# Encoder layer with attention and Hyena convolution on one core: the sum of the two halves of the imaginary products of the long items moves from VectorE to GpSimd

## The chip, the core and the metric

The kernel runs on one core of a Trainium2 chip. Five engines work beside each other on their own instruction streams: TensorE (PE in the profile, its weight loads PEld), VectorE (DVE), ScalarE (ACT), GpSimd (POOL) and SyncE (SP, which issues most DMA transfers). They meet through semaphores. The metric is the device time of one execution in microseconds (us); less is better. It is told as the median of several runs.

## The reference

A layer is applied to two sequences, a prompt of 1024 tokens and a sample of 512, each of width 1024. After a norm, one projection feeds three groups of windowed attention and an order-2 Hyena operator; gates, two branch projections and an output projection follow. What matters here is the Hyena operator's long convolution, done twice per sequence:

```python
def _long_conv(z, h_fwd, h_bwd, skip):
    length = z.shape[1]
    c = z.shape[-1]
    kcirc = jnp.concatenate([h_fwd, jnp.zeros((1, c), jnp.float32), h_bwd[:0:-1]], axis=0)
    zf = z.astype(jnp.float32)
    spec = jnp.fft.rfft(zf, n=2 * length, axis=1) * jnp.fft.rfft(kcirc, axis=0)[None]
    y = jnp.fft.irfft(spec, n=2 * length, axis=1)[:, :length]
    return y + zf * skip.astype(jnp.float32)
...
    zz = hx1.astype(f32) * _long_conv(hv, filt[:, 0, 0], filt[:, 0, 1], skip[0])
    zz = hx2.astype(f32) * _long_conv(zz, filt[:, 1, 0], filt[:, 1, 1], skip[1])
```

## The kernel before, in words

One program holds the whole layer: norm and the first projection with the filters of the convolution, then six half-groups of attention, then the Hyena convolutions, then gates, branches and output. The convolutions are the list `ITEMS`: eight long items (the prompt, 256 channels at a time, two convolutions each) and four wide ones (the sample). The change touches the long items only. They are counted here from item 0 to item 7.

The transform is done by matrix products against tables. One long item goes through these steps; every engine has its own loop over the items, in an order that is written out by hand, so nothing is scheduled at run time:

- TensorE, for item i, in this order: the signal's spectrum in four pairs of PSUM banks, `Z0` to `Z3` (L1464), with filter spectra `K0` to `K3` between them (L1471, in the order K0 Z0 K1 K2 Z1 K3 Z2 Z3); transposes of the next item's signal (L1544); the inverse transform of frequency blocks x = 0 and 1 (`inverse(i, (0, 1))`, L1526); filter spectra of the next item (L1471, 54 matmuls); the inverse of blocks x = 2 and 3 (L1526). Each block x has two halves, h = 0 and h = 1, and block x needs pair p = x of the product below: it waits on the semaphore `f_y`.
- VectorE, for item i: `product_long(i, p)` for the pairs p = 0 to 3, which multiplies the spectrum of the signal (read from PSUM) by that of the filter (in SBUF); two instructions of 128x1024 make the real products `pr`, two more the imaginary products `pi` (L2256; for p = 0 four of half that size, L2253 and L2254, take the place of the last two); then, before the change, one instruction adds the two halves of `pi` (L2266). Then comes `time_butterfly(i + 1)`, which combines the next item's transposed signal, six instructions that read and write SBUF alone (L2055, L2056 of 128x1024 and L2059 to L2062 of 128x512); then `recombine(i, 0)` and `recombine(i, 1)` after the inverse transform (L2329 to L2349).
- GpSimd, for item i: `combine_long(i, p)` for p = 0 to 3: add the two halves of `pr` (L1191), then two instructions of 128x512 that join it with `pi` (L1195, L1196); the second increments `f_y`. After items 2, 3, 6 and 7 it also issues the DMA that stores the result (L1231).
- ScalarE copies the spectra, transposes and inverse results out of PSUM (L1846 for the inverse).

`pr` and `pi` have two buffers each (pair p uses number p % 2). VectorE may overwrite `pr` once GpSimd's L1191 of two pairs earlier is done (`f_r`), and `pi` once L1196 of two pairs earlier is done (`f_y`). `recombine(i, 0)` needs half h = 0 of all four blocks, so of block 3 also. `bank_free4` to `bank_free7` tell that VectorE has read a bank of Z to the end, which here also means that the product is there; banks 4 and 5 are those of even pairs (real, imaginary), 6 and 7 those of odd pairs.

Of the kernel before, what the change touches and what calls it, by code (L numbers as in the profile page):

```python
# [21 lines left out]
ALU = mybir.AluOpType  # L22
# [38 lines left out]
FQ = 256  # L61
# [187 lines left out]
def build(nc, ins, cst, y_p, y_s):  # L249
# [9 lines left out]
    with ExitStack() as ctx:  # L259
        def sem(name):  # L260
            return ctx.enter_context(nc.semaphore(name))
# [8 lines left out]
        def part(n, at=None):  # L270
            if at is not None:
                top[0] = at
            a = top[0]
            top[0] += n
            assert top[0] <= ARENA, (top[0], ARENA)
            return mem[:, a:a + n]
# [106 lines left out]
        pq = [part(8 * FQ) for _ in range(2)] + pq_late  # L383
# [60 lines left out]
        S = {n: sem(n) for n in names}  # L444
# [118 lines left out]
        def take(n):  # L563
            return [place(next(turns) % 4) for _ in range(n)]
# [7 lines left out]
        tt, uk, uz, ui = [take(NTILE // 2)], [dict(enumerate(take(K0_UNITS)))], [], []  # L572
# [92 lines left out]
        def fbank(u):  # L665
            return u[0]

        def wait_ready(eng, u):
            eng.wait_ge(bank_ready[u[0]], u[1] + 1)

        def wait_free(eng, u):
            eng.wait_ge(bank_free[u[0]], u[1] + 1)
# [418 lines left out]
        def _(pool):  # L1091
# [92 lines left out]
            def combine_long(i, p):  # L1184

                g = PR0[i] + p
                pr, pi = pq[p % 2], pq[2 + p % 2]
                y = yf[:, 2 * p:2 * p + 2, :].rearrange("p b (a c) -> p b a c", a=2)
                part_ = pi[:, 0:4 * FQ].rearrange("p (b a c) -> p b a c", b=2, a=2)
                wait_free(pool, uz[i][2 * p])  # L1190
                nc.gpsimd.tensor_tensor(yf[:, 2 * p:2 * p + 2, :].rearrange("p b c -> p (b c)"), pr[:, 0:4 * FQ], pr[:, 4 * FQ:8 * FQ],  # L1191
                                        ALU.add).then_inc(S["f_r"], 1)
                pool.wait_ge(S["f_r"], g + 1)
                pool.wait_ge(S["f_im"], g + 1)
                nc.gpsimd.tensor_tensor(y[:, :, 0, :], y[:, :, 0, :], part_[:, :, 1, :], ALU.subtract)  # L1195
                nc.gpsimd.tensor_tensor(y[:, :, 1, :], y[:, :, 1, :], part_[:, :, 0, :], ALU.add).then_inc(S["f_y"], 1)  # L1196
# [15 lines left out]
            for i in range(NI):  # L1212
                for p in range(4):
                    if wide(i):
                        combine_wide(i, 2 * p)
                        combine_wide(i, 2 * p + 1)
                    else:
                        combine_long(i, p)
                s, q, o = ITEMS[i]
                if i + 1 == NI:  # L1220
                    w_allmax(pool, PREPARED)
                    w_allmax(pool, PREPARED + 1)
                if o == 1:
                    pool.wait_ge(S["f_post"], 2 * (i + 1))
                    if i + 1 == NI:
                        for sl in range(3):
                            pool.wait_ge(ot_out[sl], 16 * ot_count(6 * NT - 1))
                        load_og(0)
                        load_og(1)
                    c, nch = chans(i)  # L1230
                    pool.dma_start(hy_d[c:c + nch, :, TOK0[s]:TOK0[s] + LENS[s]].rearrange("c p t -> p c t"),  # L1231
                                   zc_of(i)).then_inc(hy_out[q % 2], 16)
# [721 lines left out]
        def _(dve):  # L1954
            steps = [0]

            def chain(op):

                op.then_inc(S["dve_steps"], 1)
                steps[0] += 1  # L1960

            def settle():
                dve.wait_ge(S["dve_steps"], steps[0])
# [274 lines left out]
            def product_long(i, p):  # L2238

                ur, um = uz[i][2 * p], uz[i][2 * p + 1]  # L2240
                g = PR0[i] + p
                for u, out, done, part_ in ((ur, pq[p % 2], "f_r", 0), (um, pq[2 + p % 2], "f_y", 1)):
                    wait_ready(dve, u)
                    if g >= 2:
                        dve.wait_ge(S[done], g - 1)
                    for b in range(2):
                        z = ps[:, fbank(u), FQ * b:FQ * b + FQ]
                        o = out[:, 4 * FQ * b:4 * FQ * b + 4 * FQ].rearrange("p (k a c) -> p k a c", k=2, a=2)
                        k = kf[:, p, b:b + 2, :, :]
                        if part_ == 1 and p == 0:  # L2250
                            zz = z.unsqueeze(1).to_broadcast([P, 2, FQ])
                            kl = kfl[:, FQ * b:FQ * b + 2 * FQ].rearrange("p (k c) -> p k c", k=2)
                            chain(dve.tensor_tensor(o[:, :, 0, :], zz, kl, ALU.mult))  # L2253
                            op = dve.tensor_tensor(o[:, :, 1, :], zz, k[:, :, 1, :], ALU.mult)  # L2254
                        else:
                            op = dve.tensor_tensor(o.rearrange("p k a c -> p (k a) c"),  # L2256
                                                   z.unsqueeze(1).to_broadcast([P, 4, FQ]),
                                                   k.rearrange("p k a c -> p (k a) c"), ALU.mult)
                        if b == 0:
                            chain(op)  # L2260
                        else:
                            op.then_inc(bank_free[fbank(u)], 1)
                settle()
                wait_free(dve, um)
                pi = pq[2 + p % 2]
                dve.tensor_tensor(pi[:, 0:4 * FQ], pi[:, 0:4 * FQ], pi[:, 4 * FQ:8 * FQ], ALU.add).then_inc(S["f_im"], 1)  # L2266

            def product_wide(i, n):

# [27 lines left out]
            def product(i):  # L2297
                settle()
                for n in range(1, K0_UNITS):
                    wait_free(dve, uk[i][n])  # L2300
                for p in range(4):
                    if wide(i):
                        wait_free(dve, uk[i][K0_UNITS + p])
                        product_wide(i, 2 * p)
                        product_wide(i, 2 * p + 1)
                    else:
                        for n in kernel_units(p):
                            wait_free(dve, uk[i][n])
                        product_long(i, p)
# [317 lines left out]
```

## Time and profile before

| | before |
|---|---|
| median of 3 runs | 2691.35 us (2690.87 to 2692.02) |
| profiled execution, its own time | 2692.71 us |
| its span in the profile | 2690.9 us |
| mean granted TensorE clock | 0.983 of full speed |
| TensorE matmul busy | 2571.4 us (96%) |
| VectorE busy | 1665.7 us (62%) |
| ScalarE busy | 951.5 us (35%) |
| GpSimd busy | 454.8 us (17%) |

The span runs from the first to the last instruction that the profiler saw. Shares are means over all stages: they do not tell who waits for whom inside the long items, which last from about 1350 to 1731 us. A granted clock of 1.00 means 2.4 GHz, 0.50 means 1.2 GHz.

### The profile page before, as it was taken

Reading aid. Unit: us, or ns where it says so; the run is one execution under the profiler, and the core shown is the slowest. Engines: PE = TensorE matmul, PEld = TensorE weight load, DVE = VectorE, ACT = ScalarE, POOL = GpSimd, SP = SyncE. Lnnn points to the kernel's source line nnn. Section 1 sums busy time; section 2 is a strip of 40 time slices with the busy share of each in tenths; the row PEclk is TensorE's granted clock in tenths of the full one; section 3 lists DMA queues with packets and bytes.
Section 4 is the critical chain, followed back from the end, with each engine's and each line's share of the span. In section 5 each row is a group of like instructions: output and inputs, shape, how many; then the busy total and the mean of one; then the engine's idle time right before and its main releaser. Section 6 shows DMA issues by size and latency. Waiting matters only on the chain.

```text
span 2690.9 us, 35720 instructions
## 1 busy us (share of the span) xinstructions
PE 2571.4 (96%) x14020; PEld 1499.6 (56%) x14020; DVE 1665.7 (62%) x2353; ACT 951.5 (35%) x1803; POOL 454.8 (17%) x446
## 2 busy tenths in 40 slices
PE   6999999999999999999799999899979999999997
PEld 3444443466667767666556666566434444444486
DVE  5656656456767677666479898866883334533543
ACT  5322221245555555555433333232441112311232
POOL 0103235300000000000045353513100000000000
PEclk9999999999999999999799999999999999999999
DMA  5735663433433444434622433526422120110132
GB/s 192 283 104 192 239 237 143 172 112 130 163 133 136 147 153 146 159 124 171 241 89 104 149 144 110 185 110 217 141 84 79 63 78 17 47 32 32 55 95 79
DMA packets 153455, 355.73 MB, mean 132 GB/s; under 512 B 8137, under 2 KB 110773, under 8 KB 146504
## 3 DMA queue, kind: packets, MB, share of 16 engines
q1 hardware_dynamic: 134504, 245.03, 26.8%
q0 software_dynamic: 18640, 102.11, 9.8%
q10 hardware_dynamic: 144, 6.29, 0.7%
q8 instruction: 113, 1.85, 0.3%
q14 instruction: 54, 0.44, 0.1%
HBM read 221.19 MB, written 138.51 MB: 134 GB/s over the span
## 4 chain that ended last, share of the span: by engine, by line
PE 84%; DVE 6%; DMA 4%; issue 2%; ACT 2%; SPq 0%; POOL 0%; DVEq 0%; ACTq 0%; POOLq 0%
PE ps L1283 57%; PE ps L1471 6%; PE ps L1526 6%; PE ps L1464 5%; PE ps L1440 3%; PE ps L1412 2%; PE ps L1425 2%; PE ps L1363 2%; DMA s_og<-mem 2%; DMA mem<-c_dec 1%; PE ps L1544 1%; DVE mem L2447 1%; DMA s_hy<-mem 1%; ACT mem L839 1%; DVE mem L864 1%
## 5 line engine op out<-in xcount | busy, mean ns | idle before, releaser
L1283 PE MATMUL ps<-mem 128*128 128x512 f16 (+1 forms) x9312 | 1747.3, 348 | 19.1 <-DVE mem L864 5.4
L1283 PEld LDWEIGHTS ps<-mem 128*128 128x128 f16 x9312 | 927.8, 102 | 808.8 <-issue 73.0
L839 ACT ACTIVATE mem<-mem 128x2048 f16<-128x2048 f32 (+1 forms) x56 | 108.6, 1940 | 388.7 <-DVE mem L857 388.5
L2148 DVE TENSOR_TENSOR mem<-ps,mem 128x512 f32<-128x512 f32 (+2 forms) x144 | 79.7, 554 | 199.0 <-PE ps L1412 198.4
L1471 PE MATMUL ps<-mem 128*128 128x512 f16 (+1 forms) x1080 | 193.8, 338 | 0.0
L864 DVE SCALAR_TENSOR_TENSOR mem<-mem 128x2048 f16<-128x2048 f32 (+1 forms) x56 | 129.5, 2312 | 78.7 <-ACT mem L839 78.7
L1756 ACT ACTIVATE mem<-ps 128x512 f32<-128x512 f32 (+1 forms) x144 | 72.2, 501 | 283.9 <-PE ps L1425 283.5
L827 POOL PARTITION_ALL_REDUCE mem<-mem x56 | 45.3, 811 | 749.7 <-DVE mem L820 728.6
L1464 PE MATMUL ps<-mem 128*128 128x512 f32 x384 | 169.6, 592 | 1.1 <-DVE mem L2279 1.1
L1526 PE MATMUL ps<-mem 128*128 128x256 f32 x768 | 169.1, 379 | 0.0
L1526 PEld LDWEIGHTS ps<-mem 128*128 128x128 f32 x768 | 144.5, 190 | 19.5 <-issue 0.5
L1471 PEld LDWEIGHTS ps<-mem 128*128 128x128 f16 x1080 | 106.2, 98 | 86.7 <-issue 9.1
L1748 ACT ACTIVATE mem<-mem 128x256 f32<-128x256 f32 (+1 forms) x288 | 129.6, 455 | 43.2 <-DVE mem L2154 42.9
L2204 DVE TENSOR_TENSOR mem<-mem 128x1024 f16<-128x1024 f32 x96 | 117.0, 1219 | 35.2 <-ACT mem L1775 34.6
L1183 POOL DMA_DIRECT2D s_og<-mem x72 | 39.4, 548 | 588.1 <-ACT mem L1764 574.0
L2256 DVE TENSOR_TENSOR mem<-ps,mem 128x1024 f32<-128x1024 f32 x112 | 129.3, 1211 | 9.4 <-PE ps L1464 9.3
L2082 DVE SCALAR_TENSOR_TENSOR mem<-ps,mem 128x512 f32<-128x512 f32 x96 | 67.8, 742 | 104.8 <-PE ps L1363 76.1
L1925 ACT ACTIVATE mem<-ps,mem 128x512 f32<-128x512 f32 x69 | 46.1, 683 | 238.6 <-PE ps L1283 238.6
L820 DVE TENSOR_REDUCE mem<-mem 128x1 f32<-128x2048 f32 (+1 forms) x56 | 123.2, 2202 | 7.2 <-DMA mem<-in_w_in 7.0
L1464 PEld LDWEIGHTS ps<-mem 128*128 128x128 f32 x384 | 72.9, 190 | 83.9 <-issue 79.9
L1440 PE MATMUL ps<-mem 128*128 128x64 f32 x896 | 119.0, 271 | 0.0
L1440 PEld LDWEIGHTS ps<-mem 128*128 128x128 f32 x896 | 114.8, 197 | 0.0
(195 smaller groups left out, 2583.2 us busy)
## 6 DMA issues: line engine op xcount, KB each, us to landing
s_ks<-mem SPq DMA_DIRECT2D x96, 512.0 KB, 2.6
mem<-s_ks SPq DMA_DIRECT2D x23, 2048.0 KB, 8.7
mem<-in_w_in SPq DMA_DIRECT2D x44, 1024.0 KB, 5.5
s_uc<-mem POOLq DMA_DIRECT2D x24, 768.5 KB, 6.0
mem<-s_uc SPq DMA_DIRECT2D x18, 1024.0 KB, 5.9
s_sums<-mem POOLq DMA_DIRECT2D x16, 1024.0 KB, 4.4
s_taps<-mem POOLq DMA_DIRECT2D x8, 2048.0 KB, 8.4
mem<-s_sums SPq DMA_DIRECT2D x32, 512.0 KB, 4.0
```

The lines of the kernel that those rows point to most:

```text
L820: dve.tensor_reduce(amax[b % 3], raw_of(b).rearrange("p k c -> p (k c)"), AX.X, ALU.max, apply_absolute_value=True).then_inc(S["w_amax"], 1)
L839: act.activation(w_place(b)[:, 0, 0:chunks(b)], raw_of(b), ACT.Copy, scale=wscale[b % 3]).then_inc(S["w_hi"], 1)
L864: dve.scalar_tensor_tensor(w[:, 1], raw_of(b), wscale[b % 3], w[:, 0], ALU.mult, ALU.subtract).then_inc(S["w_lo"], 1)
L1283: mm = pe.matmul(out, lhs(a, k), rhs(b, k), start=(k == 0 and x == 0), stop=(k == kc - 1 and x == 2))
L1440: mm = pe.matmul(ps[:, 6 + t % 2, c], pt[N % 2][:, x, P * b:P * b + P], vring[:, 2 * v_slot(H, vi // 2) + vi % 2, c], start=(b == 0), stop ...
L1464: mm = pe.matmul(out, ftab[:, P * tab:P * tab + P], a[:, comp, :], start=(x == 0), stop=(x == len(terms) - 1))
L1471: mm = pe.matmul(out, ftab16[:, a, KERNEL_TABS.index(tab), :], slab[:, xs, z, b, j, :], start=(y == 0 and v == 0), stop=(y == len(terms) - ...
L1526: mm = pe.matmul(ps[:, fbank(u), FQ * lane + oc:FQ * lane + oc + w], yf[:, 2 * p + b, FQ * im + c:FQ * im + c + P], itab[:, col:col + w], ...
L1748: act.activation(pr[N % 2][:, x, 0:kw], lg[N % 2][:, x, 0:kw], ACT.Exp, bias=o[:, c:c + 1], accum_out=o[:, c + HH:c + HH + 1]).then_inc(S[ ...
L2148: dve.tensor_tensor(l[:, :, c0:c1], ps[:, 2 + N % 2, :].rearrange("p (x c) -> p x c", x=2)[:, :, c0:c1], bias, ALU.add).then_inc(S["a_bias ...
L2204: dve.tensor_tensor(piece_part(p, z, 1), px_half(p, z if shifted(p) else 1 - z), piece_part(p, z, 0), ALU.subtract).then_inc(S["p_lo"], 1)
L2256: op = dve.tensor_tensor(o.rearrange("p k a c -> p (k a) c"), z.unsqueeze(1).to_broadcast([P, 4, FQ]), k.rearrange("p k a c -> p (k a) c") ...
```

## The change

The instruction that adds the two halves of `pi` is taken out of `product_long` on VectorE, with the two waits in front of it, and put into `combine_long` on GpSimd between the sum of the real halves and the two joining instructions. There are 32 of it (eight items, four pairs).

```diff
--- before.py
+++ after.py
@@ -1190,6 +1190,8 @@
                 wait_free(pool, uz[i][2 * p])
                 nc.gpsimd.tensor_tensor(yf[:, 2 * p:2 * p + 2, :].rearrange("p b c -> p (b c)"), pr[:, 0:4 * FQ], pr[:, 4 * FQ:8 * FQ],
                                         ALU.add).then_inc(S["f_r"], 1)
+                wait_free(pool, uz[i][2 * p + 1])
+                nc.gpsimd.tensor_tensor(pi[:, 0:4 * FQ], pi[:, 0:4 * FQ], pi[:, 4 * FQ:8 * FQ], ALU.add).then_inc(S["f_im"], 1)
                 pool.wait_ge(S["f_r"], g + 1)
                 pool.wait_ge(S["f_im"], g + 1)
                 nc.gpsimd.tensor_tensor(y[:, :, 0, :], y[:, :, 0, :], part_[:, :, 1, :], ALU.subtract)
@@ -2260,10 +2262,6 @@
                             chain(op)
                         else:
                             op.then_inc(bank_free[fbank(u)], 1)
-                settle()
-                wait_free(dve, um)
-                pi = pq[2 + p % 2]
-                dve.tensor_tensor(pi[:, 0:4 * FQ], pi[:, 0:4 * FQ], pi[:, 4 * FQ:8 * FQ], ALU.add).then_inc(S["f_im"], 1)
 
             def product_wide(i, n):
 
```

The instruction order of GpSimd at the first pair of the first long item, before (the row with x20 is the last of attention's stores; the words in brackets are the semaphores that the instruction waits for):

```order
L1183 DMA s_og<-mem 128x264 [waits a_oevac] x20
L1191 ISA
L1191 TENSOR_TENSOR mem<-mem 128x1024 [waits bank_free4]
L1195 TENSOR_TENSOR mem<-mem 128x2x256 [waits f_im,f_r]
L1196 TENSOR_TENSOR mem<-mem 128x2x256
L1191 TENSOR_TENSOR mem<-mem 128x1024 [waits bank_free6]
```

And after the change, where two lines were put in, so that L1195 and L1196 became L1197 and L1198:

```order
L1183 DMA s_og<-mem 128x264 [waits a_oevac] x20
L1191 ISA
L1191 TENSOR_TENSOR mem<-mem 128x1024 [waits bank_free4]
L1194 TENSOR_TENSOR mem<-mem 128x1024 [waits bank_free5]
L1197 TENSOR_TENSOR mem<-mem 128x2x256 [waits f_im,f_r]
L1198 TENSOR_TENSOR mem<-mem 128x2x256
L1191 TENSOR_TENSOR mem<-mem 128x1024 [waits bank_free6]
```

A fourth instruction, L1194, stands in the pair; it waits for VectorE to have read the bank of the imaginary spectrum, and `f_im`, which L1197 waits for, now comes from GpSimd itself.

VectorE at the end of a long item before, from the last pair's products (L2256) to the butterfly of the next item:

```order
L2256 TENSOR_TENSOR mem<-ps,mem 128x1024 [waits bank_ready6,f_r,bank_free1,bank_free0]
L2256 TENSOR_TENSOR mem<-ps,mem 128x1024
L2256 TENSOR_TENSOR mem<-ps,mem 128x1024 [waits f_y,bank_ready7]
L2256 TENSOR_TENSOR mem<-ps,mem 128x1024
L2266 TENSOR_TENSOR mem<-mem 128x1024 [waits bank_free7,dve_steps]
L2055 TENSOR_TENSOR mem<-mem 128x1024 [waits bank_free1,bank_ready7,bank_free0,dve_steps,bank_free3,bank_free2]
L2056 TENSOR_TENSOR mem<-mem 128x1024
```

And after the change, where the lines of the products are L2258 and those of the butterfly L2057 and L2058:

```order
L2258 TENSOR_TENSOR mem<-ps,mem 128x1024 [waits bank_ready6,f_r,bank_free1,bank_free0]
L2258 TENSOR_TENSOR mem<-ps,mem 128x1024
L2258 TENSOR_TENSOR mem<-ps,mem 128x1024 [waits f_y,bank_ready7]
L2258 TENSOR_TENSOR mem<-ps,mem 128x1024
L2057 TENSOR_TENSOR mem<-mem 128x1024 [waits bank_free1,bank_ready7,bank_free0,dve_steps,bank_free3,bank_free2]
L2058 TENSOR_TENSOR mem<-mem 128x1024
```

The sum is gone, and the butterfly follows the products at once; its waits are the same.

## Rows read from the trace of the kernel before

**Rows 1.** The page: its first line.
```profile
span 2690.9 us, 35720 instructions
```

**Rows 2.** Busy time by stretch, items 1 and 6 (length, then busy by engine, clock).
```profile
1401.90:1448.80 46.90, 46.90 (x222) 30.47 (x221) 42.39 (x52) 16.83 (x30) 21.17 (x12) 1.00 0.32 113
...
1636.20:1683.00 46.80, 46.80 (x222) 30.38 (x221) 42.31 (x51) 16.82 (x30) 21.19 (x12) 1.00 0.32 113
```

**Rows 3.** Timeline of TensorE, item 2: blocks 0 and 1, blocks 2 and 3, what follows.
```profile
1464.66 7.07 PE L1526 MATMUL ps<-mem 128*128 128x256 f32 x32
...
1477.47 7.07 PE L1526 MATMUL ps<-mem 128*128 128x256 f32 x32
...
1484.38 4.05 PE L1471 MATMUL ps<-mem 128*128 128x512 f16 x18
```

**Rows 4.** Timeline of GpSimd, item 2: start, length, line, idle before it.
```profile
1451.20 2.37 POOL L1191 TENSOR_TENSOR mem<-mem 128x1024 f32<-128x1024 f32 x1 [20.58 <-DVE mem L2256]
1454.98 1.27 POOL L1195 TENSOR_TENSOR mem<-mem 128x512 f32<-128x512 f32 x1 [1.42 <-DVE mem L2266]
...
1457.45 2.35 POOL L1191 TENSOR_TENSOR mem<-mem 128x1024 f32<-128x1024 f32 x1
...
1473.14 2.12 POOL L1195 TENSOR_TENSOR mem<-mem 128x512 f32<-128x512 f32 x1 [1.23 <-DVE mem L2266]
1475.22 2.25 POOL L1196 TENSOR_TENSOR mem<-mem 128x512 f32<-128x512 f32 x1
```

**Rows 5.** Timeline of VectorE: the butterfly before item 0, then item 2.
```profile
1339.23 1.22 DVE L2056 TENSOR_TENSOR mem<-mem 128x1024 f32<-128x1024 f32 x1
...
1448.78 2.35 DVE L2256 TENSOR_TENSOR mem<-ps,mem 128x1024 f32<-128x1024 f32 x2
...
1453.62 1.22 DVE L2266 TENSOR_TENSOR mem<-mem 128x1024 f32<-128x1024 f32 x1
...
1466.87 4.60 DVE L2256 TENSOR_TENSOR mem<-ps,mem 128x1024 f32<-128x1024 f32 x4
...
1474.06 2.29 DVE L2056 TENSOR_TENSOR mem<-mem 128x1024 f32<-128x1024 f32 x1
...
1476.38 1.64 DVE L2059 SCALAR_TENSOR_TENSOR mem<-mem 128x512 f32<-128x512 f32 x1
```

**Rows 6.** Timeline, end of item 2: inverse copy; first products of item 3.
```profile
1482.85 0.60 ACT L1846 ACTIVATE mem<-ps 128x512 f32<-128x512 f32 x1 [1.13 <-PE ps L1526]
...
1495.62 2.35 DVE L2256 TENSOR_TENSOR mem<-ps,mem 128x1024 f32<-128x1024 f32 x2
```

**Rows 7.** Timeline of GpSimd, filter stage: a sum, and a wait on itself.
```profile
500.22 3.86 POOL L1113 TENSOR_TENSOR mem<-mem 128x1024 f32<-128x1024 f32 x1
504.38 0.74 POOL L1116 DMA_DIRECT2D s_sums<-mem  x1 [0.30 <-POOL mem L1113]
```

**Rows 8.** Line L1191 by itself: ns min/median/max, first and last start.
```profile
L1191 POOL TENSOR_TENSOR mem<-mem x32: 2348/2362/2391, 1352.2 to 1703.8; 128x1024 f32<-128x1024 f32 x32
```

**Rows 9.** Timeline, items 0 and 7: GpSimd's second pair; VectorE's start; blocks 2, 3.
```profile
1360.78 2.36 POOL L1191 TENSOR_TENSOR mem<-mem 128x1024 f32<-128x1024 f32 x1 [2.34 <-DVE mem L2256]
...
1683.01 2.35 DVE L2256 TENSOR_TENSOR mem<-ps,mem 128x1024 f32<-128x1024 f32 x2
...
1712.88 7.07 PE L1526 MATMUL ps<-mem 128*128 128x256 f32 x32
```

**Rows 10.** Timeline of TensorE, gate stage: after a wait, without one, after another.
```profile
1936.60 1.08 PE L1592 MATMUL ps<-mem 128*128 128x128 f32 x4 [3.01 <-DVE mem L2458]
1937.47 6.42 PE L1283 MATMUL ps<-mem 128*128 128x512 f16 x24
1943.73 0.60 PE L1592 MATMUL ps<-mem 128*128 128x128 f32 x4
1944.16 5.34 PE L1283 MATMUL ps<-mem 128*128 128x512 f16 x24
...
1985.50 0.63 PE L1592 MATMUL ps<-mem 128*128 128x128 f32 x4 [2.76 <-DVE mem L2458]
```

## The prediction

> **What bounds the kernel now.** I read the busy time by stretch first, over the long items. One item lasts 46.84 us, the distance from VectorE's first product of item 2 to that of item 3 (1448.78 and 1495.62) [rows 5, 6]. In item 1 TensorE is busy 46.90 of 46.90 us, in item 6 46.80 of 46.80, and the four items between read the same [rows 2]. So TensorE never waits there and sets the period; VectorE works about 42 us of an item, GpSimd 21. Work taken from VectorE is therefore worth nothing by itself. What can change the time is that something TensorE needs comes too late.
>
> The timelines of item 2 tell what that would be. TensorE starts the inverse of blocks 0 and 1 at 1464.66 and that of blocks 2 and 3 at 1477.47; what follows begins at 1484.38, so a pair of blocks takes 6.91 us, one block 3.46, half a block 1.73 [rows 3]. Block 3 begins at 1480.93. It needs pair 3 of the product, which GpSimd hands over when its last instruction ends, at 1475.22 + 2.25 = 1477.47 [rows 4]. That is 3.46 us of slack now, the number on which everything turns.
>
> It is also a loop. ScalarE copies the first half of block 3 at 1482.85 [rows 6]; that releases VectorE's recombination, after which the next item's products start at 1495.62 [rows 6], 14.69 us after block 3 began. GpSimd's first sum follows the first product by 1451.20 - 1448.78 = 2.42 us [rows 4, 5]. If block 3 comes late by d, the next item's products, GpSimd's work and the next block 3 all come late by d; nothing catches up, and each item adds its own d again.
>
> **The change part by part.** VectorE loses 32 instructions of 1.22 us [rows 5]. In front of `f_y` its sum was one link before GpSimd's; behind it nothing of VectorE's in these items holds TensorE up. So the removal is worth zero by itself, covered by TensorE's own full 46.8 us; it brings the butterfly earlier.
>
> GpSimd gains 32 sums of 128x1024. The trace has the same shape on the same engine in L1191: 2.36 us, 2.35 to 2.39 over 32 [rows 8]. All of these run while VectorE makes products out of PSUM, so that company costs nothing. The start of the new sum waits for VectorE to finish the imaginary products; in pair 0 they are done by 1453.62, when VectorE starts its own sum [rows 5], and L1191 ends at 1453.57 [rows 4]: no wait. Behind it L1197 now waits for GpSimd's own semaphore. No such wait between two sums is in the trace; from VectorE's sum (1453.62 + 1.22 = 1454.84) to L1195 (1454.98) it is 0.14 [rows 4, 5], and from a GpSimd sum to a DMA issue of its own 0.30 [rows 7]. I take 0.14, the same kind of instruction, and keep 0.30 for the range. The two joining instructions take 1457.45 - 1454.98 = 2.47 us [rows 4].
>
> So a pair costs GpSimd 2.36 + 2.36 + 0.14 + 2.47 = 7.33 us, and four from 1451.20 end at 1480.52. VectorE no longer delays it. With 0.14 for the semaphore TensorE could go on at 1480.66, and it needs 1480.93: by this alone the change costs nothing, by 0.27 us.
>
> **What comes on top.** VectorE's butterfly reads and writes SBUF alone, and in the trace such an instruction and one of GpSimd never overlap. L2056 takes 1.22 us when GpSimd is idle and 2.29 when it meets L1195 [rows 5]; L1195 takes 2.12 and L1196 2.25 in place of 1.27 [rows 4]. The ends show the turns: L1195 ends at 1475.26, L2056 at 1476.35, 1.09 later; L1196 at 1477.47, 1.12 later; L2059 at 1478.02, 0.55 later. They alternate, each waiting for the other's whole instruction.
>
> The Trainium skill ("SBUF — State Buffer", section "SBUF: two separate sides") says this: VectorE and GpSimd share one port pair as an exclusive lock, taken by a VectorE instruction with two SBUF inputs, and the loser blocks for the whole instruction. The turns above agree, and so does the undisturbed L1191 under products that read one input from PSUM. Without such a lock pair 3 would be done at 1480.52 and nothing would wait.
>
> Now the schedule. VectorE's imaginary products of pair 3 wait for `f_y` of pair 1, at 1451.20 + 14.66 = 1465.86; they take half of the 4.60 us of four [rows 5], so the butterfly begins near 1468.2, some 4.7 us before its present place. GpSimd is then in pair 2 and has seven instructions left, and the butterfly's six fall between them. With the turns above (VectorE 1.09 and 0.55; GpSimd 1.12 for a joining one, 2.36 - 0.14 = 2.22 for a sum, since 1.27 fell to about 1.13): the new sum of pair 2 ends at 1470.58, L2055 1471.67, join 1472.80, L2056 1473.89, join 1475.02 (pair 2 done, needed at 1477.47), L2059 1475.57, sum 1477.79, L2060 1478.34, sum 1480.56, L2061 1481.11, join 1482.24, L2062 1482.79, join 1483.92. TensorE resumes at 1484.06, 3.13 us late. Whether L2055 or the new sum goes first at 1468.2 changes this by under 0.1. Pairs 0 and 1 are done at 1458.5 and 1465.9, before blocks 0 and 1 want them (1464.66 and 1468.1).
>
> Bounds of the 3.13: from below, only the 1.82 us that the butterfly costs GpSimd today (1477.47 - 1473.14 = 4.33 for two that take 2.51 alone [rows 4]), which makes it 1.55. From above, 0.30 for the own semaphore in four pairs (0.64 more), and each of the four small turns at half of an undisturbed L2056, 0.61 for 0.55 (0.24 more), which makes it 4.0.
>
> **What the wait does to TensorE.** After a wait of 3.01 us in the gate stage four matmuls took 1.08 us, and 0.60 without one; the 24 behind them 6.42 in place of 5.34: 1.56 us lost, at 1.2 GHz for a while. After 2.76 us four took 0.63 [rows 10]. My wait, as the profile would print it (from the end of block 2, which its rows put 0.16 late), is 2.97, nearer to the first. What is lost in the first half of block 3 stays in the loop; the rest lies beside VectorE's recombination. I take 1.2 of 0 to 1.56.
>
> **The sum.** Items 1 to 6: 6 x (3.13 + 1.2) = 26.0. Item 0 starts its pairs earlier against TensorE: its second sum is at 1360.78 [rows 9], so pair 3 is done at 1360.78 + 22.0 + 3.4 = 1386.2 and is needed at 1480.93 - 93.68 = 1387.25: no wait. Item 7: products from 1683.01, pair 3 at 1683.01 + 35.14 + 0.14 = 1718.29, needed at 1712.88 + 3.46 = 1716.34 [rows 9]: 1.95 and, after so short a wait, no clock loss. Together 28 us. Behind item 7 stand the recombination, the store, a load and the wide items in one chain, so nothing takes it back. On the profiled execution's own 2692.71 us (span 2690.9 [rows 1]) it makes 2720.7, on the median of 2691.35 it makes 2719, which I state.
>
> The Trainium skill ("GPSIMD Engine Reference", section "4.1 Engine selection") puts a two-input sum on GpSimd at about twice VectorE's time. That would be 2 x 1.22 = 2.44 where the row has 2.36, which by an estimate from that page alone makes the wait 0.3 us longer and the sum 2 us more; the row decides.
>
> **The rivals.**
> - Clock holds: the same waits, but TensorE resumes at full speed as after 2.76 us. 6 x 3.13 + 1.95 = 20.7, 2712; with the low bound 1.55 it is 6 x 1.55 + 0.4 = 9.7, 2701.
> - No wait, so not slower: the butterfly does not meet GpSimd's last pair, or in such a turn VectorE alone waits. Then pair 3 is ready 0.27 us before it is needed and the time stays 2691. For it speaks that margin; against it that pairs dearer by 0.07 us each already use it up, and that L1195 and L1196 are both stretched today [rows 4]. A gain would need a wait of TensorE in these items, and there is none [rows 2].
> - A dear sum: one sum in the filter stage took 3.86 us [rows 7]. At that price a pair is 1.5 longer, block 3 6 us later in every item and 4.9 in item 0: 6 x 10.7 + 7.9 + 4.9 = 77, 2768. Against it stands the narrow spread of L1191 [rows 8].
>
> **How the numbers follow.** Waits with the clock falling: 0.60, around 2719, up to 6 x (4.0 + 1.56) + 2.8 + 1.56 = 38, 2729, where item 7 pays the high bound and the clock too. Clock holds: 0.25, 2701 to 2712. No wait: 0.09. Dearer than 2729: 0.06. The range 2701 to 2729 holds the first two. About 0.2% is what a measurement of this kernel can tell from no change, 5.4 us; so slower 0.90, the same 0.08, faster 0.02.
>
> **What would show it.** Item period near 51 us; TensorE idle about 3 us before the second half of the second L1526 stretch of items 1 to 6, released by GpSimd's L1198, and granted clock under 1.00 behind it; the new sum L1194 at 2.36 us; L2057 and L2058 stretched and L2061 to L2064 at 1.1 us or more, between GpSimd's instructions. I am wrong if the period stays 46.84, or if TensorE waits at blocks 0 to 2, or if L1194 is much longer than L1191.

## The result: 2721.79 us, 1.1% slower, and the profile after

The changed kernel takes 2721.79 us (median of 4 runs, 2720.86 to 2722.49), the kernel before 2691.68 us beside it. The ratio is 1.0112, with a 95% interval of 1.0094 to 1.0129: about 30 us slower. Forecast was 2719 us.

The page of the changed kernel, its span, its busy times and the chain that ended last by engine:

```profile
span 2719.1 us, 35688 instructions
PE 2584.9 (95%) x14020; PEld 1506.9 (55%) x14020; DVE 1680.1 (62%) x2321; ACT 951.3 (35%) x1803; POOL 539.7 (20%) x478
PE 73%; DVE 9%; POOL 8%; DMA 4%; issue 3%; ACT 2%; SPq 0%; DVEq 0%; POOLq 0%; ACTq 0%
```

VectorE has 32 instructions less, as the change says, and yet more busy time than before (the table ahead has 1665.7): what it lost in work it spends inside longer instructions. GpSimd is now on the chain that ended last with 8%.

What TensorE waited for in the long items (who, for whom, total us, times, longest):

```profile
PE ps L1528 <- POOL mem L1198: 17.9, 7, 2.9
```

Before, [rows 2] had no idle time there at all. The timeline of TensorE shows the seven places: each row with a wait is block 3 of one of the items 1 to 7. The row without one is block 2 of item 2, for comparison:

```profile
1435.72 5.28 PE L1528 MATMUL ps<-mem 128*128 128x256 f32 x16 [2.88 <-POOL mem L1198]
...
1480.78 3.62 PE L1528 MATMUL ps<-mem 128*128 128x256 f32 x16
1487.26 5.11 PE L1528 MATMUL ps<-mem 128*128 128x256 f32 x16 [2.86 <-POOL mem L1198]
...
1538.64 3.69 PE L1528 MATMUL ps<-mem 128*128 128x256 f32 x16 [2.56 <-POOL mem L1198]
...
1588.56 5.38 PE L1528 MATMUL ps<-mem 128*128 128x256 f32 x16 [2.84 <-POOL mem L1198]
...
1639.77 5.38 PE L1528 MATMUL ps<-mem 128*128 128x256 f32 x16 [2.43 <-POOL mem L1198]
...
1690.98 5.38 PE L1528 MATMUL ps<-mem 128*128 128x256 f32 x16 [2.43 <-POOL mem L1198]
...
1742.17 3.69 PE L1528 MATMUL ps<-mem 128*128 128x256 f32 x16 [1.84 <-POOL mem L1198]
```

Two things are to be seen: the wait of 2.4 to 2.9 us in items 1 to 6 and 1.84 in item 7, and that the same 16 matmuls, 3.69 us at full clock, take 5.1 to 5.4 in five of the six longer ones. The granted clock behind the waits of items 1, 3 and 4 (stretch, length, busy times each with its count in brackets; the clock is the number behind the last bracket):

```profile
1435.70:1437.50 1.80, 1.78 (x4) 1.50 (x5) 0.00 (x0) 0.00 (x0) 0.00 (x0) 0.50 0.20 82
...
1538.60:1540.40 1.80, 1.76 (x8) 1.61 (x9) 0.00 (x0) 0.00 (x0) 0.00 (x0) 1.00 0.39 164
...
1588.50:1590.30 1.80, 1.74 (x6) 1.45 (x7) 0.00 (x0) 0.00 (x0) 0.00 (x0) 0.67 0.20 82
```

In item 1 TensorE ran at 1.2 GHz after a wait of 2.88 us, in item 3 at 2.4 GHz after one of 2.56. In item 4 the clock fell only behind the wait: it was 1.00 from 1588.56 to 1588.90, and 0.50 from 1589.20 on. Items 5 and 6 read like item 4, item 2 like item 1.

GpSimd's timeline in item 2 answers to [rows 4]; L1194 is the new sum, L1197 and L1198 are the two joining instructions. The first three rows are pair 0; from 1471.49 on it is the end of pair 2 and the whole of pair 3:

```profile
1454.51 2.36 POOL L1191 TENSOR_TENSOR mem<-mem 128x1024 f32<-128x1024 f32 x1 [18.93 <-DVE mem L2258]
1456.90 2.36 POOL L1194 TENSOR_TENSOR mem<-mem 128x1024 f32<-128x1024 f32 x1
1459.40 1.27 POOL L1197 TENSOR_TENSOR mem<-mem 128x512 f32<-128x512 f32 x1
...
1461.87 2.35 POOL L1191 TENSOR_TENSOR mem<-mem 128x1024 f32<-128x1024 f32 x1
...
1471.49 2.34 POOL L1194 TENSOR_TENSOR mem<-mem 128x1024 f32<-128x1024 f32 x1
1473.98 2.07 POOL L1197 TENSOR_TENSOR mem<-mem 128x512 f32<-128x512 f32 x1
1476.01 2.24 POOL L1198 TENSOR_TENSOR mem<-mem 128x512 f32<-128x512 f32 x1
1478.22 2.79 POOL L1191 TENSOR_TENSOR mem<-mem 128x1024 f32<-128x1024 f32 x1
1480.97 2.80 POOL L1194 TENSOR_TENSOR mem<-mem 128x1024 f32<-128x1024 f32 x1
1483.92 1.52 POOL L1197 TENSOR_TENSOR mem<-mem 128x512 f32<-128x512 f32 x1
1485.41 1.70 POOL L1198 TENSOR_TENSOR mem<-mem 128x512 f32<-128x512 f32 x1
```

And VectorE's in item 2, which answers to [rows 5]: the first products, then from the last imaginary products to the end of the butterfly and the start of the recombination:

```profile
1452.08 2.35 DVE L2258 TENSOR_TENSOR mem<-ps,mem 128x1024 f32<-128x1024 f32 x2
...
1469.31 2.35 DVE L2258 TENSOR_TENSOR mem<-ps,mem 128x1024 f32<-128x1024 f32 x2 [0.99 <-POOL mem L1198]
1471.59 3.33 DVE L2057 TENSOR_TENSOR mem<-mem 128x1024 f32<-128x1024 f32 x1
1474.84 2.29 DVE L2058 TENSOR_TENSOR mem<-mem 128x1024 f32<-128x1024 f32 x1
1477.16 1.64 DVE L2061 SCALAR_TENSOR_TENSOR mem<-mem 128x512 f32<-128x512 f32 x1
1478.73 2.83 DVE L2062 SCALAR_TENSOR_TENSOR mem<-mem 128x512 f32<-128x512 f32 x1
1481.49 2.84 DVE L2063 SCALAR_TENSOR_TENSOR mem<-mem 128x512 f32<-128x512 f32 x1
1484.25 1.75 DVE L2064 SCALAR_TENSOR_TENSOR mem<-mem 128x512 f32<-128x512 f32 x1
1491.41 0.69 DVE L2327 TENSOR_TENSOR mem<-mem 128x512 f32<-128x512 f32 x1 [5.42 <-ACT mem L1848]
```

Pair 0 costs 1461.87 - 1454.51 = 7.36 us. In pair 3 all four of GpSimd's instructions are stretched, and all six of the butterfly's: 14.4 us from 1471.59 to 1486.00, where the undisturbed butterfly of e7 below takes 4.8. The ends take turns: L1197 of pair 2 ends at 1476.05, L2058 at 1477.13, L1198 at 1478.25, L2061 at 1478.80. So each instruction does its own work only after the other engine's has ended. GpSimd is done at 1487.11, 35.03 us after VectorE's first product, and TensorE goes on 0.15 later. The slow butterfly holds up nothing else: VectorE is idle for 5.42 us behind it, until ScalarE has copied the late block 3.

### The profile page after: what moved, and what is told of

The parts are those of the page before. It is cut to its first block, busy times and chain, and to the rows that moved or that the text cites. A ratio compares the mean times of both kernels' runs of the same rounds, so it can differ in the third digit from the quotient of the medians.

```text
span 2719.1 us, 35688 instructions
## 1 busy us (share of the span) xinstructions
PE 2584.9 (95%) x14020; PEld 1506.9 (55%) x14020; DVE 1680.1 (62%) x2321; ACT 951.3 (35%) x1803; POOL 539.7 (20%) x478
## 4 chain that ended last, share of the span: by engine, by line
PE 73%; DVE 9%; POOL 8%; DMA 4%; issue 3%; ACT 2%; SPq 0%; DVEq 0%; POOLq 0%; ACTq 0%
PE ps L1285 56%; PE ps L1442 3%; PE ps L1528 3%; POOL mem L1194 3%; POOL mem L1191 3%; PE ps L1473 2%; PE ps L1414 2%; PE ps L1466 2%; PE ps L1427 2%; PE ps L1365 2%; POOL mem L1198 2%; POOL mem L1197 2%; DMA s_og<-mem 2%; DMA mem<-c_dec 1%; DVE mem L2445 1%
## 5 line engine op out<-in xcount | busy, mean ns | idle before, releaser
L1528 PE MATMUL ps<-mem 128*128 128x256 f32 x768 | 179.6, 394 | 17.9 <-POOL mem L1198 17.9
L1528 PEld LDWEIGHTS ps<-mem 128*128 128x128 f32 x768 | 150.3, 198 | 42.1 <-issue 20.9
L2258 DVE TENSOR_TENSOR mem<-ps,mem 128x1024 f32<-128x1024 f32 x112 | 129.4, 1214 | 18.9 <-PE ps L1466 12.9
L1466 PEld LDWEIGHTS ps<-mem 128*128 128x128 f32 x384 | 72.9, 190 | 83.9 <-issue 79.9
L1442 PEld LDWEIGHTS ps<-mem 128*128 128x128 f32 x896 | 115.3, 197 | 0.0
```

The costliest lines, as they stand in the source:

```text
L1442: mm = pe.matmul(ps[:, 6 + t % 2, c], pt[N % 2][:, x, P * b:P * b + P], vring[:, 2 * v_slot(H, vi // 2) + vi % 2, c], start=(b == 0), stop ...
L1466: mm = pe.matmul(out, ftab[:, P * tab:P * tab + P], a[:, comp, :], start=(x == 0), stop=(x == len(terms) - 1))
L1528: mm = pe.matmul(ps[:, fbank(u), FQ * lane + oc:FQ * lane + oc + w], yf[:, 2 * p + b, FQ * im + c:FQ * im + c + P], itab[:, col:col + w], ...
```

## The experiments

The theory: GpSimd's longer pair by itself would just fit; the price comes from the butterfly, which now meets seven of GpSimd's instructions in place of two, and from TensorE's clock, which falls in the wait or just behind it. The rivals: the longer pair alone is the price, whatever VectorE does; every moved sum costs its share; the clock's loss is hidden.

**e1, the changed kernel with a narrow butterfly.** For items 1 to 8 the butterfly works on 16 of its 512 columns, so the rest of `signal` is left out. The line below makes the call; the butterfly's own lines, which take the number of columns, are not shown.

```diff
-                butterfly_into(signal, tz, "f_bf")
+                butterfly_into(signal, tz, "f_bf", 16 if 1 <= i <= WIDE0 else 2 * FQ)
```

> The changed kernel with the butterflies of items 1 to 8 cut to 16 of their 512 columns (what they leave out is left out of the output). Theory, VectorE's butterfly and GpSimd's sums exclude each other: pair 3 comes at most 0.6 us later than by GpSimd's own 7.33 us a pair, so TensorE waits 0 to 0.3 us at block 3, the item period goes back to about 47 us and the time to 2692 to 2695 us. Rival, GpSimd's longer pair alone holds TensorE up: the wait stays near 3 us and the time above 2712 us.

Measured: 2693.41 us beside 2693.39 of the kernel before, ratio 1.0006 (0.9995 to 1.0017). TensorE waits for GpSimd nowhere. The timeline of item 2 in e1: the new sum of pair 2, the first instruction of the butterfly, blocks 2 and 3 as one stretch, and GpSimd's last instruction:

```profile
1467.16 2.35 POOL L1194 TENSOR_TENSOR mem<-mem 128x1024 f32<-128x1024 f32 x1
1467.26 2.30 DVE L2057 TENSOR_TENSOR mem<-mem 128x32 f32<-128x32 f32 x1
...
1476.47 7.07 PE L1528 MATMUL ps<-mem 128*128 128x256 f32 x32
...
1478.18 1.26 POOL L1198 TENSOR_TENSOR mem<-mem 128x512 f32<-128x512 f32 x1
```

Pair 3 is ready at 1479.44 and block 3 begins at 1476.47 + 3.46 = 1479.93, so with 0.15 for the semaphore 0.34 us are left. All 32 sums are on GpSimd here, and they cost nothing. The two engines still take turns, but VectorE's are short: its first butterfly instruction took 2.30 us for 32 columns and ended at 1469.56, just behind the sum at 1469.51, while the sum took 2.35 us as if alone.

**e2, the kernel before with the same narrow butterfly**, as a control.

> The kernel before with the same butterflies cut to 16 of 512 columns, as a control. Both theories: TensorE is full in every item already, so nothing is gained: 2690 to 2693 us. If it falls clearly below, the butterfly itself was on the path and run e1 must be read against this one.

Measured: 2691.57 us, ratio 0.9997 (0.9987 to 1.0007). The butterfly is not on the path before, so e1 may be read as it stands.

**e3, the sum of pair 3 back on VectorE.** GpSimd takes the sums of pairs 0 to 2; an idle semaphore of an earlier stage (`root_seed`, which stands at 1) counts VectorE's.

```diff
-                wait_free(pool, uz[i][2 * p + 1])
-                nc.gpsimd.tensor_tensor(pi[:, 0:4 * FQ], pi[:, 0:4 * FQ], pi[:, 4 * FQ:8 * FQ], ALU.add).then_inc(S["f_im"], 1)
+                if p < 3:
+                    wait_free(pool, uz[i][2 * p + 1])
+                    nc.gpsimd.tensor_tensor(pi[:, 0:4 * FQ], pi[:, 0:4 * FQ], pi[:, 4 * FQ:8 * FQ], ALU.add).then_inc(S["f_im"], 1)
+                    pool.wait_ge(S["f_im"], 3 * i + p + 1)
+                else:
+                    pool.wait_ge(S["root_seed"], 1 * i + p - 3 + 2)
                 pool.wait_ge(S["f_r"], g + 1)
-                pool.wait_ge(S["f_im"], g + 1)
...
+                if p >= 3:
+                    settle()
+                    wait_free(dve, um)
+                    pi = pq[2 + p % 2]
+                    dve.tensor_tensor(pi[:, 0:4 * FQ], pi[:, 0:4 * FQ], pi[:, 4 * FQ:8 * FQ], ALU.add).then_inc(S["root_seed"], 1)
```

> The changed kernel, but the sum of pair 3 is back on VectorE; pairs 0 to 2 stay on GpSimd. Theory: GpSimd's last pair has one instruction less, and pair 3 is ready 32.9 us after the first product in place of 35.1: wait of 0.9 us at block 3 in items 1 to 6, no clock loss, none in item 7, about 2697 us. Rival, every moved sum costs its share: three quarters of 30 us, about 2714 us. Rival without exclusion: no wait, 2691 to 2692 us.

Measured: 2697.07 us, ratio 1.0015 (1.0005 to 1.0024), so some 4 us for three quarters of the move. Item 2 in e3, block 2, GpSimd's last instruction (L1201 there) and TensorE's wait for it:

```profile
1476.58 3.62 PE L1531 MATMUL ps<-mem 128*128 128x256 f32 x16
...
1478.85 1.71 POOL L1201 TENSOR_TENSOR mem<-mem 128x512 f32<-128x512 f32 x1
1480.71 3.69 PE L1531 MATMUL ps<-mem 128*128 128x256 f32 x16 [0.51 <-POOL mem L1201]
```

The products began at 1447.89, so pair 3 is ready after 32.67 us. Block 3 begins 0.67 us late (1480.71 against 1476.58 + 3.46; 0.51 as printed) where 0.9 was expected, and the clock holds. This is so in five of the items 1 to 6; in item 4 there is no such wait, since TensorE's transposes had waited 1.26 us for a signal's load before.

**e4, the sums of pairs 2 and 3 back on VectorE**, the same edit with `p < 2` and `p >= 2`, and the counts to match.

> The changed kernel, but the sums of pairs 2 and 3 are back on VectorE; pairs 0 and 1 stay on GpSimd. Theory: half of the instructions are moved and nothing waits, because they are done before the butterfly begins and pair 3 keeps over 1 us of slack: 2691 to 2693 us. Rival, every moved sum costs its share: half of 30 us, about 2707 us.

Measured: 2692.73 us, ratio 0.9999 (0.9989 to 1.0008), and no wait of TensorE for GpSimd. Item 2 in e4:

```profile
1479.90 7.07 PE L1531 MATMUL ps<-mem 128*128 128x256 f32 x32
1480.46 1.71 POOL L1201 TENSOR_TENSOR mem<-mem 128x512 f32<-128x512 f32 x1
```

Pair 3 is ready at 1482.17 and block 3 begins at 1479.90 + 3.46 = 1483.36, so with 0.15 for the semaphore 1.04 us are left, as expected. So two moved pairs cost nothing, three about 4 us and four about 30 us: a threshold, not a share. Which two pairs move was not varied: it was always the last ones that went back.

**e5, the changed kernel with useless work in the wait.** TensorE makes the second half of block 2 of a long item twice.

```diff
-                            for n, (p, im, col, oc, w) in enumerate(terms):
+                            for n, (p, im, col, oc, w) in list(enumerate(terms)) * (2 if x == 2 and h == 1 and not wide(i) else 1):
```

> The changed kernel; TensorE makes the second half of block 2 of every long item twice (the same result), 1.73 us of useless work in front of the wait at block 3. Theory, the clock falls in the wait and costs 1.1 us an item in the first half of block 3, which the loop does not give back: the wait shrinks to about 1 us, the clock holds, items 1 to 6 get back 6.8 us in all, item 0 pays 0.7 us since it had only 1 us to spare: 2715 to 2717 us, so more work in less time. Rival, the clock's loss lies beside VectorE's recombination: 2721 to 2724 us. Rival, TensorE's work is the bound: 8 x 1.73 = 13.8 us more, 2735 us.

Measured: 2717.2 us, ratio 1.0091 (1.0074 to 1.0108). That is just above the range expected and less than the changed kernel, but the intervals overlap, so it was run again beside it (e8 and e9 below).

**e6, the kernel before with the same doubled half.**

> The kernel before with the same doubled half of block 2, as a control. Both theories: TensorE has no idle time there, so it costs all of it: 8 x 1.73 = 13.8 us, about 2705 us.

Measured: 2706.36 us, ratio 1.0056 (1.0041 to 1.0071): 16.0 us over the 2690.36 beside it, 2 more than the 13.8 expected. The doubled work costs all of itself where TensorE has no idle time. For the further 2 us the profile has a place: TensorE's transposes wait 7.8 us for a signal's load (three times) where the kernel before has 5.8 (twice); this was not tested apart.

**e7, the butterfly after the last pair.** VectorE waits for pair 3 before it starts the butterfly.

```diff
+                if i < WIDE0:
+                    dve.wait_ge(S["f_y"], PR0[i] + 4)
                 if i + 1 < NI:
                     time_butterfly(i + 1)
```

> The changed kernel; VectorE waits for the last pair of the item before it starts the butterfly, so that the two never meet. Theory: pair 3 is ready 31.7 us after the first product and block 3 waits for nothing by itself, but the butterfly now ends 36.9 us after it and holds up the recombination: period 48.95 us in place of 46.84, 2.1 us in each of items 1 to 6 and 0.9 in item 7, about 2705 us. Rival, the order of the two does not matter: 2719 to 2724 us.

Measured: 2704.75 us, ratio 1.0048 (1.0033 to 1.0062), half of the loss given back by order alone. The timeline of item 2 in e7: its first products, GpSimd's last instruction, the butterfly's first, block 3, the recombination, and the first products of item 3:

```profile
1448.94 2.35 DVE L2258 TENSOR_TENSOR mem<-ps,mem 128x1024 f32<-128x1024 f32 x2
...
1479.32 1.26 POOL L1198 TENSOR_TENSOR mem<-mem 128x512 f32<-128x512 f32 x1
...
1480.61 1.23 DVE L2057 TENSOR_TENSOR mem<-mem 128x1024 f32<-128x1024 f32 x1 [12.09 <-POOL mem L1198]
1480.72 3.69 PE L1528 MATMUL ps<-mem 128*128 128x256 f32 x16 [1.14 <-POOL mem L1198]
...
1485.42 0.68 DVE L2327 TENSOR_TENSOR mem<-mem 128x512 f32<-128x512 f32 x1
...
1497.46 2.35 DVE L2258 TENSOR_TENSOR mem<-ps,mem 128x1024 f32<-128x1024 f32 x2
```

The period is 1497.46 - 1448.94 = 48.52 us (expected 48.95): L1198 is back at 1.26 us, the butterfly runs undisturbed, and the recombination follows it at once, so VectorE's own loop sets the period. One part of the expectation missed: TensorE does wait at block 3 in items 2, 5 and 6, 1.1 to 1.4 us. It has work for 46.84 us in a period of 48.52 and must be idle for the rest somewhere; in items 3, 4 and 7 its transposes wait 1.6 to 2.1 us for a signal's load instead. The clock held behind the three waits at block 3 (1.00).

**e8 and e9, the changed kernel and e5 again, on one chip.**

> The changed kernel unaltered, on the same chip as the next run, so that the two can be set against each other. 2720 to 2724 us by all theories.

> Run e5 again beside the changed kernel, since its first run stood against it only by way of the kernel before. Theory, the clock that falls in the wait is part of the price: 5 to 7 us under e8. Rival, it is hidden: 0 to 1 us over e8. Rival, TensorE's added work counts in full: 13.8 us over e8.

Measured: e8 2720.05 us (2718.75 to 2724.55), ratio 1.0100 (1.0084 to 1.0115); e9 2713.6 us (2711.6 to 2716.07), ratio 1.0079 (1.0066 to 1.0092). The runs of the two do not meet: 6.4 us less with eight times 1.73 us of work more. In e9, item 2 on TensorE, with the doubled half in the first row:

```profile
1479.18 5.35 PE L1528 MATMUL ps<-mem 128*128 128x256 f32 x24
1485.67 3.69 PE L1528 MATMUL ps<-mem 128*128 128x256 f32 x16 [1.15 <-POOL mem L1198]
```

The wait shrinks to 1.15 us, and block 3 takes 3.69 us in all five items in which TensorE waits for GpSimd (in item 3 its transposes wait 1.17 us for a signal's load instead). How large the gain is, is less sure than that there is one: e5, the same kernel on another chip, stood 26.8 us over the kernel before that ran beside it, where e9 stood 21.4 and e8 27.8 over theirs.

## Why the prediction was right, step by step

- **TensorE is the bound, and VectorE's relief is worth nothing.** Shown: e4 moves half of the sums and e1 all of them, and the time stays. (The 1.22 us that the prediction took for one of VectorE's sums is the shortest of the 32; their median is 1.42. Since the relief is worth nothing, this changes nothing.)
- **A pair at 7.33 us, a semaphore at 0.14.** It is 7.36 in pair 0; L1197 starts 0.14 behind L1194 (1459.40 against 1456.90 + 2.36), and TensorE goes on 0.15 after GpSimd. The margin of 0.27 us without the butterfly is 0.34 in e1, which still has a narrow one. The dear sum did not come: L1194 took 2.34 to 2.81 us over 32. The 3.86 us of [rows 7], on which that rival rested, is itself a turn, which the prediction overlooked. VectorE's instruction beside it, with SBUF alone, ended at 501.87, and the sum at 504.08, 2.21 later:

```profile
499.25 2.62 DVE L2117 SCALAR_TENSOR_TENSOR mem<-mem 128x1537 f32<-128x1537 f32 x1
```

- **The turns.** Pair 3 was forecast 35.14 us after the first product and came after 35.03. The order at the start was the one forecast: the new sum of pair 2 went first (to 1473.83), and L2057 waited for it (to 1474.92). e1 makes VectorE's turns short, and the whole loss goes; e7 takes the turns away by order, and a different and smaller loss stands in their place, VectorE's late recombination.
- **The wait.** Forecast 3.13 us late, 2.97 as printed. Item 2: 1487.26 against 1480.78 + 3.46 = 1484.24, 3.02 late and 2.86 printed. Over items 1 to 6 it is 2.6 to 3.0, over item 7 2.0 (forecast 1.95). It is shorter in items 5 and 6, where block 3 of the item before ran on at 1.2 GHz beyond its first half, since that delays TensorE but not the loop. In item 3 something else delayed TensorE: its transposes began 0.26 us later behind the signal's spectrum than in item 2, and the trace names no cause.
- **The clock.** 1.2 us an item was taken. What the first half of block 3 lost is read from ScalarE's copy behind it. In item 2 the copy starts 1490.68 - 1487.26 = 3.42 us after block 3, in item 3 1540.64 - 1538.64 = 2.00:

```profile
1490.68 0.60 ACT L1848 ACTIVATE mem<-ps 128x512 f32<-128x512 f32 x1 [5.65 <-PE ps L1528]
...
1540.64 0.60 ACT L1848 ACTIVATE mem<-ps 128x512 f32<-128x512 f32 x1 [3.93 <-PE ps L1528]
```

  So 1.4 us in item 2 and none in item 3. Read the same way (copies at 1439.31, 1591.81, 1643.02 and 1694.24), items 1, 4, 5 and 6 lost 1.6, 1.3, 1.3 and 1.3. Together that is 6.8 us where 6 x 1.2 = 7.2 was taken. That the total fits is partly luck: 1.2 was picked between 0 and 1.56, and nothing in the prediction told which item would lose nothing and which 1.6. e9 against e8, 6.4 us, is an estimate of the same price from another side; it holds the added work too, for which the expectation had 0.7 in item 0.
- **The sum.** 28 us were forecast and 30 measured, 28.2 by the two spans. Block 3 of item 7 began 1742.17 after the start, and before at 1716.34; since the long items began 1.40 us earlier in this execution (VectorE's first product of item 0 at 1348.33, before at 1349.73), the long items cost 27.2. Behind block 3 of item 7 the changed kernel took 2.4 us more. Of these 1.5 come before the end of the next 64 inverse matmuls (47.9 us after block 3 began, before 46.4); in e1, which is no slower, that stretch lasted 47.8, so it is not put down to the change. The rest was not followed up.
- **The Trainium skill's exclusive lock** ("SBUF — State Buffer", "SBUF: two separate sides") held in the timelines read here: instructions of VectorE that read one input from PSUM ran beside GpSimd's sums (two in 2.35 us, beside a sum of 2.36 us), those with two inputs in SBUF took turns with them. The rule told that there would be turns; how many fell on the path had to be read from the two timelines.

## What to carry to other kernels

Before moving work from VectorE to GpSimd, lay the two engines' timelines beside each other and count which VectorE instructions with both inputs in SBUF will meet GpSimd's: here each meeting cost each engine the other's instruction. Count the slack of the engine that waits for the result, in its own loop, and not the busy shares: here 62% and 17% said that there was room, but the longer pairs alone left 0.3 us of the 3.46 us of slack, and the turns took more than that. Where TensorE's clock falls with a wait, filling part of the wait with work that changes nothing can be cheaper than leaving it empty (e9, 6.4 us under e8).

## What was not expected of the hardware

- A VectorE instruction of 32 columns takes 2.30 us when it comes just behind a GpSimd sum (e1), so being narrow did not protect VectorE's instruction. It did protect GpSimd's: its sums that met the narrow butterfly took 2.35 and 2.38 us, those of pair 3 beside the full one 2.79 and 2.80.
- After waits of 2.43 us TensorE's clock fell in items 5 and 6, after 2.56 in item 3 it did not. In e8, waits of 2.54 and 2.61 were both followed by 5.38 us for block 3. Nor does the clock always fall inside the wait: in items 4 to 6 TensorE resumed at 1.00 and was at 0.50 some 0.6 us later. The length of the wait alone does not tell; what else decides stays open here.
